# Decoder layer on eight cores: chunk transposes and mLSTM state products moved in the order of the second stage

### Which function is being tuned?

```python
def gated_delta_rule(q, k, v, g, beta, s0):
    ...
    m_low = jnp.where(strict, jnp.einsum('nbhik,nbhjk->nbhij', kb, k) * decay, 0.0)
    rhs = jnp.concatenate([v * beta[..., None], kb * jnp.exp(G)[..., None]], axis=-1)
    sol = lax.linalg.triangular_solve(m_low + jnp.eye(c, dtype=jnp.float32), rhs, ...)
    ...   # then a scan over the chunks that carries S

def mlstm_chunkwise(q, k, v, i_pre, f_pre, c0, n0, m0):
    ...
        cs = a_end[..., None, None] * cs + jnp.einsum('bhck,bhcv->bhkv', kc * wk[..., None], vc)
        ns = a_end[..., None] * ns + jnp.einsum('bhck,bhc->bhk', kc, wk)
```

### What was edited?

In the list, `TK` of chunk a goes from behind `P` to behind `X` of level 2, right after `A` of the pair before. `CNP` of chunk a goes from behind `X` of level 5 to behind `P` of level 5, right after `TKM` of chunk b. `CNP` of chunk b goes from behind `X` of level 6 to behind `Q` of level 6, right before `W`. The last pair keeps its own entries for levels 5 and 6, and only `TK` moves in it. Nothing else is changed: the same instructions, in another order.

```diff
@@ -1402,11 +1402,11 @@
         for a in range(0, NC, 2):
             b, pa, pb, na, nb = a + 1, a - 2, a - 1, a + 2, a + 3
             side = {(1, "X"): [("A", pa), ("D", na)], (1, "P"): [("CH", pa), ("E1", na)],
-                    (2, "X"): [("A", pb), ("D", nb), ("E2", na)], (2, "P"): [("CH", pb), ("TK", a), ("E1", nb)],
+                    (2, "X"): [("A", pb), ("TK", a), ("D", nb), ("E2", na)], (2, "P"): [("CH", pb), ("E1", nb)],
                     (3, "X"): [("TV", a), ("E2", nb), ("E3", na), ("E3", nb)], (3, "P"): [("TK", b)],
                     (4, "X"): [("TV", b), ("G", na)], (4, "P"): [("TKM", a), ("GF", na)],
-                    (5, "X"): [("G", nb), ("CNP", a)], (5, "P"): [("TKM", b)], (5, "Q"): [("GF", nb)],
-                    (6, "X"): [("CNP", b), ("GE", a), ("GE", b)], (6, "Q"): [("W", a), ("W", b)]}
+                    (5, "X"): [("G", nb)], (5, "P"): [("TKM", b), ("CNP", a)], (5, "Q"): [("GF", nb)],
+                    (6, "X"): [("GE", a), ("GE", b)], (6, "Q"): [("CNP", b), ("W", a), ("W", b)]}
             if b == OWN_C:
                 side[3, "X"] = [("TV", a), ("G", na), ("E3", na)]
                 side[3, "P"] = [("TK", b), ("GF", na)]
@@ -1416,6 +1416,7 @@
                 side[5, "P"] = [("TKM", b)]
                 side[5, "Q"] = [("M1", b), ("NW", b)]
                 side[6, "X"] = [("TKM", na), ("GE", a)]
+                side[6, "Q"] = [("W", a)]
```

### What does the profiler show before the change?

The page is one execution under the profiler, slowest core; times in us unless marked ns, Lnnn a source line. Parts: engine busy times, 40 slices in busy tenths (PEclk is TensorE's granted clock), DMA queues, the critical chain, the costliest instruction groups (busy, mean ns, idle before and its releaser), DMA issues.

```text
span 663.1 us, 15408 instructions; the slowest of 8 cores (656.4 to 663.1 us)
## 1 busy us (share of the span) xinstructions
PE 604.7 (91%) x6533; PEld 549.5 (83%) x6533; DVE 348.8 (53%) x745; ACT 226.1 (34%) x562; POOL 104.3 (16%) x105
## 2 busy tenths in 40 slices
PE   6899957969899999978899999798999999999996
PEld 5567946859799999978789888687888599999996
DVE  6789997495567855416748495654541131110001
ACT  4403540654513252127355555231421241110100
POOL 6620040032234225222102000000000000000000
PEclk9999985979899999996999999999999989999999
DMA  8511422331113353023303008000897369988820
GB/s 219 168 63 41 134 67 32 97 96 49 39 35 80 75 92 84 2 58 62 62 3 64 2 8 239 20 2 26 272 322 263 127 174 325 317 284 291 295 94 34
DMA packets 31843, 78.21 MB, mean 118 GB/s; under 512 B 6182, under 2 KB 15536, under 8 KB 31648
## 3 DMA queue, kind: packets, MB, share of 16 engines
q1 hardware_dynamic: 30976, 76.29, 39.2%
q0 software_dynamic: 800, 0.95, 0.7%
HBM read 74.37 MB, written 2.26 MB: 116 GB/s over the span
## 4 chain that ended last, share of the span: by engine, by line
PE 41%; DVE 6%; ACT 5%; issue 2%; DMA 2%; DVEq 0%; POOL 0%; SPq 0%; ACTq 0%; POOLq 0%
PE ps L2267 20%; PE ps L1644 7%; PE ps L2302 2%; PE ps L2330 2%; DVE regA L1989 2%; PE ps L1690 2%; DMA s_mem<-memT_in 1%; PE ps L1696 1%; PE ps L1677 1%; ACT regH L1916 1%; ACT regA L1890 1%; ACT regA L1876 1%; PE ps L1742 1%; DVE regA L2028 1%; PE ps L1713 1%
## 5 line engine op out<-in xcount | busy, mean ns | idle before, releaser
L648 PE MATMUL ps<-regA_ra,more_ra 128*128 128x344 f32 (+1 forms) x288 | 94.7, 329 | 5.0 <-DVE regW_ra L1214 4.9
L649 PE MATMUL ps<-regH_ra,more_ra 128*128 128x344 f32 (+1 forms) x288 | 93.2, 324 | 0.0
L650 PE MATMUL ps<-regA_ra,regW_ra 128*128 128x344 f32 (+1 forms) x288 | 93.0, 323 | 0.0
L648 PEld LDWEIGHTS ps<-regA_ra,more_ra 128*128 128x128 f32 x288 | 55.3, 192 | 5.8 <-issue 5.3
L649 PEld LDWEIGHTS ps<-regH_ra,more_ra 128*128 128x128 f32 x288 | 55.1, 191 | 0.4 <-issue 0.2
L650 PEld LDWEIGHTS ps<-regA_ra,regW_ra 128*128 128x128 f32 x288 | 55.2, 192 | 0.0
L2479 DVE TENSOR_TENSOR s_mem<-ps,s_mem 128x132 f32<-128x132 f32 x24 | 7.1, 294 | 79.2 <-PE ps L2267 75.6
L609 POOL TENSOR_TENSOR more_ra<-regW,cst 128x1024 fp32r<-128x1024 f32 x11 | 21.1, 1920 | 135.8 <-PE ps L650 87.2
L1222 DVE RECIPROCAL acc<-acc 128x344 f32<-128x344 f32 (+2 forms) x12 | 23.6, 1964 | 32.8 <-ACT acc L910 32.6
L1644 PE MATMUL ps<-regA 64*64 64x64 f32 (+1 forms) x972 | 36.2, 225 | 5.0 <-DVE regA L2021 2.6
L1644 PEld LDWEIGHTS ps<-regA 64*64 64x64 f32 (+1 forms) x972 | 32.1, 138 | 8.9 <-issue 4.1
(11 more groups left out here) (486 smaller groups left out, 1239.3 us busy)
## 6 DMA issues: line engine op xcount, KB each, us to landing
regA<-wst_in SPq DMA_DIRECT2D x40, 512.0 KB, 5.5
regH<-wst_in SPq DMA_DIRECT2D x40, 512.0 KB, 5.5
regW<-w_in_in SPq DMA_DIRECT2D x27, 512.0 KB, 4.2
feat<-wst_in SPq DMA_DIRECT2D x8, 384.0 KB, 7.1
s_mem<-scr_h SPq DMA_DIRECT2D x24, 96.0 KB, 4.4
s_mem<-scr SPq DMA_DIRECT2D x20, 96.0 KB, 4.8
regA<-xT_in SPq DMA_DIRECT2D x2, 688.0 KB, 8.9
regA<-xT_in SPq DMA_DIRECT2D x1, 1376.0 KB, 17.6
```

The costliest lines, as they stand in the source:

```text
L648: pe.matmul(bank[:, 0:bw(b)], hi, in_hi[:, k, blk(b)], start=(k == 0), stop=False)
L649: pe.matmul(bank[:, 0:bw(b)], hi, in_lo[:, k, blk(b)], start=False, stop=False)
L650: ins = pe.matmul(bank[:, 0:bw(b)], lo, in_hi[:, k, blk(b)], start=False, stop=(k == KT - 1))
```

### What were the times without the change?

| | before |
|---|---|
| median of 3 runs | 665.74 us |
| profiled execution | 665.09 us |
| its span, slowest core | 663.1 us |
| TensorE busy | 604.7 us (91%) |
| VectorE busy | 348.8 us (53%) |
| ScalarE busy | 226.1 us (34%) |
| second stage in the trace | about 295 to 425 us |

### What was predicted before the run?

The prediction took TensorE as the bound nearly everywhere in the second stage. It summed 2.1 - 0.6 - 0.2 = 1.3 us, plus 0.2 us for TK's VectorE part, to 667.2 us, 8 in 10 between 665.2 and 668.6.

### Did it help?

The kernel now needs 0.97% more time.

The change made the kernel slower: 672.77 us against 666.13 us for the kernel before in the same series (medians of ten runs each), a ratio of 1.0097 with a 95% interval from 1.0081 to 1.0113. By the ratio that is 6.5 us more. The predicted 667.2 us was too low, and the time lies above its range, which ended at 668.6 us.

What follows compares the result with a forecast made beforehand.

Steps and rivals of the forecast that it cites:

- CNP filled a hole of ScalarE's making: Before Q of level 6: CNP of chunk b ran 367.20 to 368.14 while ScalarE, busy until 367.71, delayed Q's copy.
- it leaves TensorE idle for about 1 us there, Q starts no earlier: Ahead of Q of level 6, with CNP of chunk b moved behind Q: about 1 us idle, no earlier Q.
- 0.7 us in each of three pairs: At W of level 6: W later by CNP's 0.87 us, less the 0.1 to 0.2 us W had waited.
- the term that was written as 2.1 us: CNP of chunk b behind Q of level 6: a loss of 0.7 us per pair, 2.1 us in three pairs.
- 0.6 us: CNP of chunk a joining TKM ahead of Q of level 5: a gain of 0.2 us in each of three pairs.
- 0.2 us: TK of chunk a joining A: a gain of 0.2 us in all, in the middle pairs at most.
- 0.15 to 0.2 us for a separate group of 128-row products: On TensorE: estimated extra cost of each separate group, from turning between 64-row and 128-row products.
- I add 0.2 us: TK's VectorE part ahead of the fills of level 2: may delay level 3 where VectorE is full, 0.2 us lost.
- Only a few waits of 0.1 to 0.3 us: TensorE in the second stage: products follow one another nearly everywhere, with only these short waits between them.
- The way to the other side: CNP's slot costs only 0.2 us per pair, eight or nine separate groups give 0.2 us each: 664.7 us; no chance given.

### Why was the prediction wrong?

Some names first. Each pair of chunks ends its matrix inversion with two runs of 24 small products, X and then Q of level 6, and W applies the result with 24 large ones. CNP is a run of products for the mLSTM state, TK and TKM are transposes. Q has to wait for a copy of X by ScalarE.

The main cause: the change takes CNP of chunk b (0.94 us of products) out of a hole that ScalarE makes between X and Q of level 6. TensorE then stands idle for 1.00 us, and behind it its granted clock falls from 1.00 to half in 21 of 24 cases (eight cores, three pairs), so that Q, CNP and W take 6.75 or 8.33 us instead of the 4.63 of Q and W before. With that move alone the kernel took 671.0 us; with the whole change but for that move, 665.79 us; with the whole change and other work in the hole, 668.93 us; with the hole closed on ScalarE's side, 663.9 us. The kernel before took 665.64 us in the runs beside these.

Point by point:

- "CNP filled a hole of ScalarE's making", and "it leaves TensorE idle for about 1 us there, Q starts no earlier": right. The hole measured 1.00 us in each of the three pairs, and ScalarE ended it.
- "0.7 us in each of three pairs", for CNP's place behind Q: this is the step that failed. It counted the products that follow the hole at the durations of the kernel before, as if the clock would stay up. The place alone costs 0.52 us (5.15 less 4.63, in the cases whose clock stayed up); the clock adds 1.6 or 3.2 us to it. On the mean core the three pairs took 21.4 us in place of 13.9, so the term that was written as 2.1 us measured 7.5 us.
- "0.6 us" gained by CNP of chunk a beside TKM, and "0.2 us" by TK: not there. With these two moves alone the time was that of the kernel before (ratio 1.0003). In the stretch from the first pair to the second they gave 0.11 us, and in the next they lost 0.61 us. The estimate behind both terms, 0.15 to 0.2 us for a separate group of 128-row products, took six of 24 products that last 2.92 us as 0.66 us; they are 0.73. Against the 0.80 us of six transposes that leaves 0.07 us, and 0.11 us for two groups is in line with it.
- "I add 0.2 us" for TK's VectorE part ahead of the fills: right in kind, too small. In the pair in which VectorE has the last chunks to prepare, X of level 3 waits 1.05 us for its fill, and the stretch is 0.61 us longer.
- "Only a few waits of 0.1 to 0.3 us" on TensorE: a misreading. In the third pair every core of the kernel before also waited 1.46 us for VectorE at about 395 us, and 0.7 to 2.7 us in the gap told below.
- The way to the other side, eight or nine separate groups of 128-row products saving 0.2 us each: the runs speak against it, as the two other moves save six such groups and the time stays the same.

Not all of the 7.5 us reached the end. From the end of W of the third pair to the first product of R, at the end of the stage (L1759 before), the kernel before took 38.7 to 41.0 us and the kernel after 37.8 to 38.6. The difference is an idle gap of 0.7 to 2.7 us, on TensorE alone and inside a run of twelve products, for which the profile names no releaser; on two cores a lower clock follows it. Core 2 of the kernel before:

```profile
414.55 0.33 PE L1713 MATMUL ps<-regH 128*64 128x64 f32 x3
416.75 0.50 PE L1713 MATMUL ps<-regH 128*64 128x64 f32 x9 [1.88 <-issue]
```

It came at the end of the load of the output weights (DMA share on this core 1.00 from 408 to 412 us and 0.75 from 412 to 416). In the kernel after, seven cores have no such gap and one has 0.52 us. On the median core that gives back about 2 us (39.8 against 37.8). With the 0.61 us at level 3 less the 0.11 us won between the first two pairs the sum is 7.5 + 0.5 - 2.0 = 6.0 us; that product of R started 5.65 us later on the median core (453.05 against 447.4), and the run was 6.5 us longer. What makes the gap was not tried. It is not only a matter of when TensorE arrives, as the kernel with other work in the hole reached this place late too and had gaps of up to 1.97 us. A late fetch of instructions is one possibility, which no run here tests.

The profile of before held a hint. In its windows, core 2, the granted clock (third figure from the end) is 0.84 and then 0.50 where the stage begins and TensorE is busy 5.91 and 7.55 us of ten:

```profile
290.00:300.00 10.00, 5.91 (x67) 5.39 (x65) 2.95 (x7) 5.10 (x15) 5.05 (x11) 0.84 0.22 59
300.00:310.00 10.00, 7.55 (x130) 7.28 (x130) 5.42 (x10) 6.59 (x26) 0.99 (x1) 0.50 0.51 76
```

The page "TensorE: Matmul & The Clock Gate" of the Trainium skill, section "HAM oscillation — how this bites in real kernels", tells how a kernel whose TensorE waits between bursts of products falls back to half of the clock and pays for it in the next burst. The trace agrees that a wait can be followed by half clock and a slower burst, with 6.75 or 8.33 us where full clock gives 5.15. It differs in the size of the wait: the page's kernel waited some 3 to 5 us for its data, and here 1.00 us was enough.

### What carries over to other kernels?

Before a product is moved out of its place, see what stands in its place afterwards. If it sat in another engine's wait, it becomes a hole, and the price can be the clock of all that follows as well as the product's time in its new place: price the products behind the hole at half clock as the bad case, not at the durations of the trace before. Where such a hole exists, look at the order of the engine that makes it. With the whole change in place, turning two ScalarE steps round took about 8 us off and ended 0.2% below the kernel before, with an interval that nearly reaches no gain (0.9965 to 0.9997); the same turn in the kernel before was not run. Regrouping TensorE's products (one run of transposes and one of state products per pair) gave nothing.

### What did the runs show of the hardware?

- A single idle microsecond was followed by a fall of the granted clock from 1.00 to half in 21 of 24 cases with the whole change and in 19 of 24 with the one move. The rest, with the same rows ahead of them, kept it.
- What the second pair gets goes with what the first had. On all 16 cores of these two kernels a first pair at about 8.33 us was followed by a second at about 6.75, and a first pair that kept its clock (5.15 us) by a second at about 8.33. So it is not chance alone, though the instructions of the pairs and cores are the same; what sets it for the first pair was not isolated.
- The length of the idle time does not decide by itself. In the kernel after, core 0, X of level 3 waited 1.05 us at 387 us, between runs of 48 products in 1.6 us, and the clock from 380 to 390 us was 1.00. In the kernel before TensorE waited 1.46 us at about 395 us on every core, and the clock was 1.00 up to 400 us on all eight. Core 2, the products and the window behind them:

```profile
395.26 0.34 PE L1625 MATMUL ps<-own_feat,feat 64*64 64x64 f32 x8 [1.46 <-DVE regA L2000]
396.00:400.00 4.00, 4.00 (x90) 3.58 (x86) 3.40 (x6) 0.49 (x1) 0.00 (x0) 1.00 0.02 4
```

- In the same way the gap near 415 us left the clock at 1.00 at its longest (2.72 us, core 5), while one of 1.60 us on core 4 was followed by 0.65 (416 to 420 us). Ahead of the hole at level 6 stand only 24 products in 1.58 us (X), and behind it 24 more (Q). What else decides was not isolated.
- Added products can pay for themselves: twelve products in the trace, 1.5 us of them in each of three pairs, kept the clock up in all 24 cases and took some 4 us off the kernel that had the hole.
